# The weight stream of an eight-core encoder layer, stored in HBM as two blocks of 4 KB rows per chunk

**Profiler page.** How to read it: one execution, slowest core, us unless ns; L and a number is a source line. 1 busy time by engine, 2 the same in 40 slices (tenths; PEclk the granted TensorE clock), 3 DMA queues, 4 the chain that set the end, 5 groups by cost and what they waited for, 6 DMA issues and landing times.

```text
span 331.4 us, 4629 instructions; the slowest of 8 cores (328.7 to 331.4 us)
## 1 busy us (share of the span) xinstructions
PE 315.6 (95%) x1924; PEld 175.4 (53%) x1924; DVE 105.5 (32%) x224; ACT 51.7 (16%) x120; POOL 5.0 (2%) x16
## 2 busy tenths in 40 slices
PE   6999998999999999999999999899978999999993
PEld 3434464544445456777667678656525444444441
DVE  0009796720899564121112222203222000000003
ACT  2100102420110145232311103231000000000000
POOL 0001100000000000000020000000000000000000
PEclk9999999999999999999999999999995888888886
DMA  6999999999999999999999999999999999999970
GB/s 126 339 331 356 304 269 366 334 340 344 346 311 342 326 352 340 338 339 348 349 339 343 324 318 348 336 349 332 351 344 346 341 347 312 324 353 343 306 245 32
DMA packets 17023, 106.34 MB, mean 321 GB/s; under 512 B 2038, under 2 KB 2294, under 8 KB 4844
## 3 DMA queue, kind: packets, MB, share of 16 engines
q1 hardware_dynamic: 16464, 104.70, 93.9%
q0 software_dynamic: 528, 1.35, 1.5%
q10 hardware_dynamic: 12, 0.02, 0.0%
HBM read 105.77 MB, written 0.28 MB: 320 GB/s over the span
## 4 chain that ended last, share of the span: by engine, by line
PE 80%; DMA 9%; DVE 9%; issue 1%; ACT 0%; ACTq 0%; DVEq 0%
PE acc L878 31%; PE part L878 15%; PE part L898 13%; DMA raw<-stream 8%; PE part L1098 7%; DVE near_cc L794 3%; DVE near_ch L794 3%; PE turn L1115 2%; PE part L1134 2%; PE turn L1026 2%; PE turn L1077 1%; DMA gate_rows<-gate_in 1%; PE turn L1032 1%; PE part L1158 1%; PE turn L1087 1%
## 5 line engine op out<-in xcount | busy, mean ns | idle before, releaser
L878 PE MATMUL acc<-raw,consts_sb 128*64 128x256 f32 x512 | 59.9, 383 | 0.0
L898 PE MATMUL part<-raw,raw 128*128 128x512 f32 x128 | 58.4, 616 | 0.2 <-DMA raw<-stream 0.2
L878 PEld LDWEIGHTS acc<-raw,consts_sb 128*64 128x64 f32 x512 | 34.9, 137 | 24.4 <-issue 8.0
L898 PEld LDWEIGHTS part<-raw,raw 128*128 128x128 f32 x128 | 24.9, 198 | 32.6 <-issue 32.4
L878 PE MATMUL part<-raw,h 128*64 128x512 f32 (+1 forms) x144 | 36.5, 646 | 0.0
L878 PE MATMUL acc<-raw,x 128*64 128x256 f32 x256 | 36.1, 446 | 0.1
L878 PEld LDWEIGHTS acc<-raw,x 128*64 128x64 f32 x256 | 21.7, 161 | 16.1 <-issue 6.6
L743 DVE TENSOR_SCALAR stage<-acc 128x256 f32<-128x256 f32 x8 | 3.4, 424 | 62.0 <-PE acc L878 62.0
L878 PEld LDWEIGHTS part<-raw,h 128*64 128x64 f32 x144 | 10.9, 155 | 15.8 <-issue 13.2
L794 DVE SCALAR_TENSOR_TENSOR near_ch<-raw,consts_sb,near_ch 128x512 f32<-128x512 f32 x28 | 18.7, 745 | 0.0
L794 DVE SCALAR_TENSOR_TENSOR near_cc<-raw,consts_sb,near_cc 128x512 f32<-128x512 f32 x28 | 18.7, 740 | 0.0
(11 more groups left out here) (156 smaller groups left out, 299.0 us busy)
## 6 DMA issues: line engine op xcount, KB each, us to landing
raw<-stream SPq DMA_DIRECT2D x95, 1024.0 KB, 20.8
raw<-stream SPq DMA_DIRECT2D x16, 256.0 KB, 11.0
band<-bias_rows POOLq DMA_DIRECT2D x2, 512.0 KB, 14.0
consts_sb<-consts SPq DMA_DIRECT2D x1, 533.0 KB, 11.0
rows<-x_rows POOLq DMA_DIRECT2D x1, 256.0 KB, 8.0
out<-rows SPq DMA_DIRECT2D x2, 128.0 KB, 1.8
onehot_sb<-bias_table SPq DMA_DIRECT2D x1, 73.0 KB, 13.1
ln_rows<-ln_in POOLq DMA_DIRECT2D x4, 4.0 KB, 6.0
```

The source lines that it names most:

```text
L878: mm = pe.matmul(dst[a * T:(a + 1) * T], stationary[a], moving[a], start=start, stop=stop)
L898: mm = pe.matmul(part[f][:], w[:, cols], tile(raw[SLOT[CHUNK_NO["xT", half]]], k), start=half == 0 and k == 0, stop=half == 1 and k == KH - 1)
```

**Timings so far.**

- time, median of 3 runs: 332.63 us (332.53 to 333.97)
- the profiled execution: 333.18 us, span 331.4 us on core 6
- spans of the 8 cores: 328.7 to 331.4 us
- granted clock, cores 0, 1, 4, 5: 0.978 to 0.987
- granted clock, cores 2, 3, 6, 7: 0.945 to 0.948
- TensorE matmuls: busy 315.6 us, 95% of the span
- VectorE, ScalarE: busy 105.5 us, 51.7 us
- moved by DMA: 106.34 MB, mean 321 GB/s
- share of the SyncE queue in 16 DMA engines: 93.9%

**Computes.**

```python
proj = x @ w_in                                  # 1024 x 10240, split in
c_h, c_b, c_c, dq, dk, dv, mq, gl = split(proj)  # eight groups
out_a = (c_b * depthwise_conv3(c_c * c_h)) @ w_conv_out
p = softmax(q1 k1 + bias) - lam * softmax(q2 k2 + bias)      # 8 heads
out_b = rms_norm(p @ dv) * (1 - lam_init) @ w_diff_out
mk, mv = split(mem @ w_mem_kv)
out_c = softmax(mq mk / 16) @ mv @ w_mem_out                 # 4 heads
ga, gb, gc = split(sigmoid(gl + b_gate))
x = layer_norm(alpha * x + (ga*out_a + gb*out_b + gc*out_c) @ w_o)
x = layer_norm(alpha * x + relu(x @ w_mlp1)**2 @ w_mlp2)
```

**Modification.** The host stores each chunk as two blocks, the first with the first 1024 columns of all 128 partitions and the second with the rest. Each block is 128 rows of 4 KB, 512 KB in one piece. The transfer of a chunk reads both blocks and writes the same SBUF tile as before. The quarter-chunk transfers still have rows of 2 KB, which now lie 4 KB apart in HBM and not 8 KB.

```diff
 for k in range(KH):
     for c in range(FIRST):
-        sp.dma_start(tile(raw[SLOT[c]], k), tile(stream[c], k)).then_inc(tile_ready[c][k], 16)
+        sp.dma_start(tile(raw[SLOT[c]], k), tile(stream[c, k // 2], k % 2)).then_inc(tile_ready[c][k], 16)
...
         if chunk in ENDING:
             for k in range(KH):
-                sp.dma_start(tile(raw[SLOT[c]], k), tile(stream[c], k)).then_inc(end_ready[ENDING.index(chunk)][k], 16)
+                sp.dma_start(tile(raw[SLOT[c]], k), tile(stream[c, k // 2], k % 2)).then_inc(end_ready[ENDING.index(chunk)][k], 16)
             continue
-        sp.dma_start(raw[SLOT[c]][:], stream[c]).then_inc(raw_ready[SLOT[c]], 16)
+        sp.dma_start(raw[SLOT[c]][:].rearrange("p (a n) -> p a n", a=2),
+                     stream[c].rearrange("a p n -> p a n")).then_inc(raw_ready[SLOT[c]], 16)
...
-    stream = np.stack([chunks[c].reshape(P, CHUNK) for c in CHUNKS])
+
+    stream = np.stack([chunks[c].reshape(P, 2, CHUNK // 2).transpose(1, 0, 2) for c in CHUNKS])
```

**Effect.** Slower: a run takes 1.5% more time than it did.

The changed kernel took 338.25 us, the median of four runs (336.98 to 338.52), against 332.63 us before. The ratio over all of the runs is 1.0152 (95% interval 1.013 to 1.0175), so it is 1.5% slower: 5.1 us by the ratio, 5.6 us between the medians. A few executions of some kernels fell in a slower state, in which the cores of one die show a lower clock, and all times and ratios in this document are of the others. The profiled execution took 336.98 us. The clock is not what made the kernel slower: over the span of the profiled execution the cores were granted 0.946 to 0.992 after the change and 0.945 to 0.987 before.

What follows compares the result with a forecast made beforehand. It took the stream's rate, held by the supply eight cores share, as deciding, with TensorE also near its limit on core 6. The sum was 332.6 + 0 = 332.6 us; it predicted 333 us, range 330 to 346.

Steps and rivals of the forecast that it cites:

- main sum: Whole kernel: 332.6 us before plus 0 for the doubled rows, 332.6 us; within half a per cent had chance 0.42.
- the other side: Critical stream: each row has a fixed cost, 1.7 ns for 12,160 extra rows, about 20 us, 350 us; slower 0.35.
- everything hangs on the stream's rate: Weight stream: bytes, transfers, order, slots and semaphores stay, so only the stream's rate can change the time; no size of its own.
- doubling the rows costs nothing: 95 whole-chunk transfers: engines can carry more (441 GB/s) than the shared supply gives (about 335), so 24,320 rows add 0 us.
- the order of the bytes in HBM doesn't matter: Stream reads: the prediction gave no term; a later rival said blocks 512 KB apart slow HBM; no chance given.
- the longer issue of a transfer of 256 rows holds the stream up: SyncE: later rival, issue of 981 ns against 328 ns delays the stream; separate block transfers would restore the time; no chance.
- core 6, with its clock of 0.81, has TensorE as its limit: Core 6, 280 to 310 us: TensorE busy throughout, 0.2 us chunk wait; a faster stream gains 1 to 2 us at most.

**Why the prediction was right in its range and wrong in its main sum.**

The main cause is the number of rows. A row that goes through a DMA engine takes about 9 ns beside the time for its bytes, and the change sends 12,160 rows more through 16 engines that are busy from end to end. The extra time is in the packets (393.1 ns for 8 KB of stream, where it was 385.3 ns): the stream keeps the engines busy for 4.2 us more, the last weights land 4.9 us later, and the kernel takes about 5 us longer. That the prediction's range, 330 to 346 us, held the result is owed to its having been drawn wide towards the other side; the sum itself had nothing for the rows, and "slower" had a chance of 0.35.

- **That everything hangs on the stream's rate** was right. The DMA share was 0.99 or 1.00 before and after in nearly every stretch from 20 to 310 us. The rate from 120 to 180 us on core 6 fell from 343 to 331 GB/s, and core 0 waited 15.7 us for chunks in place of 7.0 us.

- **That doubling the rows costs nothing, because the supply that eight cores share is the limit and not the engines,** is the step that failed. It was read from 2 us in which one core moved 441 GB/s, against the usual 335. The reading was right as far as it goes: in those 2 us the 8 KB packets took 309 ns, which is 424 GB/s on 16 engines. What doesn't follow is that a longer packet is then free. The delay by contention comes on top of the packet's own time and doesn't hide it: for 8 KB of stream the median packets take 309 ns with rows of 8 KB, 318 ns with 4 KB and 336 ns with 2 KB, and the mean delay over them is 76, 75 and 81 ns (the last in a later run on a chip where rows of 4 KB had 77). More than 60% of the 8 KB packets are not delayed at all. So the cost of a row is paid, on the average of the whole stream, in full. The trace of the kernel before had this already: its medians of 84 ns for 2 KB and 309 ns for 8 KB make four rows of 2 KB 27 ns dearer than one of 8 KB, 9 ns for each extra row, and 9 x 12,160 / 16 is 6.8 us. The forecast of 333 us had 0 us for this; the measured 338.25 us is the other case in a milder form.

- **The other side, a fixed cost per row that makes 350 us,** had the right mechanism and a term three times too large. The estimate was 1.7 ns of stream for each extra row; the packets show 9 ns of one engine, 0.56 ns of 16 engines, and by the means 7.8 ns or 0.49 ns. It came from the stretch of 310 to 320 us, in which core 6 moved 289 GB/s. The prediction took 2.1 MB of it as rows of 2 KB; the trace has 802 such rows there, 1.6 MB, and 1.2 MB in rows of 8 KB. The 2 KB packets took 118 ns in the mean, where the median is 84 ns: most of what made the stretch slow was delay and not the cost of a row. (Also, 332.6 and 12,160 rows at 1.7 ns are 353 us and not 350.) With 0.49 ns in place of 1.7 ns, 12,160 rows cost 5.9 us, of which faster quarter transfers gave back 1.7 us. The Trainium skill, in "DMA: Bandwidth & Descriptors", section "Why small descriptors are slow (HBM only)", states a fixed cost of about 3 cycles per packet; the Trainium skill's section "Where 436 GB/s comes from" on the same page has 32 bytes per cycle at 850 MHz. By these, an 8 KB row is 259 cycles and two of 4 KB are 262, an estimate of 1.2% more. The slope agrees with the traces (256 cycles are 301 ns, and 8 x 37.5 ns are 300 ns); the fixed part doesn't, as 9 ns is nearer to 8 cycles than to 3, and the measured 318 against 309 ns decides.

- **That the order of the bytes in HBM doesn't matter** was left unsaid, and held for the whole chunks. With rows of 4 KB but no blocks 512 KB apart the kernel was 1.26% slower (0.86 to 1.65%) than the kernel before on the same chip, and with the blocks 1.1% (0.67 to 1.52%). With each block as a transfer of its own it was 1.44% slower (1.0 to 1.89%). It did not quite hold for the quarter chunks: their 2 KB packets took 108.5 ns in the mean with rows 4 KB apart and 121.7 ns with rows 8 KB apart, and 108.4 and 120.3 ns in the later runs. This is the 1.7 us that the change gave back; the cause is open.

- **That the longer issue of a transfer of 256 rows holds the stream up** is excluded. With rows of 4 KB in the last half of the stream only, the transfers issued from 180 to 235 us took 0.37 us each in the median, close to their shortest, and the eight cores moved 326 to 331 GB/s from 200 to 240 us, against 337 to 343 GB/s with rows of 8 KB there.

- **That core 6, with its clock of 0.81, has TensorE as its limit** held before the change and not after. Its TensorE was busy for all of the 10 us from 310 us before, and for 7.36 us after; it waited 3.0 us for chunks in place of 0.2 us, and its span went from 331.4 to 335.0 us. The stream had been only just ahead of it, so a loss of 5 us in the stream used up the lead and the rest came out at the end. A kernel where two limits are this close has little room on the slow side, though it has none to gain on the fast side.

- **The dose** confirms it. Rows of 2 KB, three times as many extra rows, made the kernel 4.2% slower (3.67 to 4.72%), 14.0 us against 4.2 us for rows of 4 KB without the two blocks. Between these two runs the stream's engine time grew by 9.3 ns of one engine for each further row.

- **What hid a part where the clock was low:** against the kernel before on the same chip, the kernel with 4 KB rows in the first half of the stream alone was 0.16% slower (-0.03 to 0.36%), and with the last half alone 0.99% (0.74 to 1.25%). On core 0 the clock was 0.90 to 0.91 already from 60 to 95 us, and near 100 us the DMA engines stood still for full slots (a share of 0.59 and 0.30). Rows that are slow before such a stop cost next to nothing. In the measurement of 332.63 against 338.25 us the clock was 1.00 in that stretch and the shares of the eight cores near 100 us were 0.91 to 1.01 before and 0.81 to 1.00 after, so there was little to hide in; no run with half of the rows was made under its conditions.

**What to carry to other kernels.**

Where the DMA share is 1.00 from end to end, the length of a row counts even at 4 and 8 KB: take the median packet for each size from the trace, and multiply the extra time of a row by the number of extra rows over the 16 engines. That other cores draw on the same memory did not make this cost disappear here. A lag in the stream costs nothing only if the engines stand still for full slots somewhere behind it, so look at the DMA share of each stretch, and at the granted clock: the stop near 100 us was long only in the runs in which the clock was low before it.

**What the runs showed of the hardware that was not expected.**

- The median packet of the stream's queue lies on one line for 1 to 8 KB: 46, 84, 159 and 309 ns, and 9 ns for packets of 4 bytes.
- The delay by contention went with the bytes and hardly with the rows: 76 ns per 8 KB with one packet, 75 with two, 81 with four (the last in a later run on a chip where two packets had 77).
- SyncE's instruction for a transfer of 256 rows took 981 ns in the median, and one of 128 rows of 4 KB took 1,026 ns in the run with two transfers per chunk, where one of 128 rows of 8 KB took 328 ns. These are of core 0. The shortest were 367 ns for 256 rows and 327 ns for 128, so most of the longer ones is waiting; what for is not shown. The last whole chunk was issued at 297.9 us after the change and at 284.1 us before. The engines were not idle for it.
- The kernel before took 332.63 us in the first measurement, at a clock of 0.94 to 0.99 over the span, and 343.18 and 343.56 us on the two chips of the later runs, at 0.90 to 0.96. In the later trace of the changed kernel the clock was 0.91 to 0.93 already from 60 to 95 us, where it had been 1.00.
